# Conformer and stick-breaking attention layer on eight cores: the gate product of attention moves from VectorE to GpSimd

## The diff under test

The function that issues the gate moves from DVE's program to POOL's. The instruction, its operands, the two waits in front of it (for ACT's copy, `s_pvc`, and for the SiLU of `z`, `s_evA`) and the semaphore that it raises (`s_gate`) stay as they are. In POOL's program it stands behind the two differences of the same slot, where in DVE's it stood behind the two scans.

```diff
--- before.py
+++ after.py
@@ -539,8 +539,21 @@
                         bg_load(e, s, (tb - 8) // 4)
                 barrier(e, bk + 1)
 
+                def pool_gate(n):
+                    for u in SUPER.get(n, []):
+                        c, qb = SLOTS[2 * u]
+                        e.wait_ge(s_pvc, s * NSUP + u + 1)
+                        e.wait_ge(s_evA, EVA[s, "z", c, qb // 4])
+                        e.tensor_tensor(out=vrev3[:, qb:qb + 2, c * 128:(c + 1) * 128],
+                                        in0=pvs[u % NPV].rearrange("p (b t) -> p b t", b=2),
+                                        in1=szT[c % 2][:, qb * 128:(qb + 2) * 128].rearrange("p (b t) -> p b t", b=2),
+                                        op=ALU.mult).then_inc(s_gate, 1)
+
                 e.memset(PiX[0][:, :, 0:1], 1.0).then_inc(s_pix0, 1)
-                for n in range(NSL):
+                for n in range(N_END):
+                    if n >= NSL:
+                        pool_gate(n)
+                        continue
                     g = s * NSL + n
                     L = slot_len(n)
                     for i in range(NWS, 24 + NWS):
@@ -1033,20 +1047,7 @@
 
                 e.memset(czero, 0.0).then_inc(s_cz, 1)
                 e.wait_ge(s_cz, s + 1)
-                def dve_gate(n):
-                    for u in SUPER.get(n, []):
-                        c, qb = SLOTS[2 * u]
-                        e.wait_ge(s_pvc, s * NSUP + u + 1)
-                        e.wait_ge(s_evA, EVA[s, "z", c, qb // 4])
-                        e.tensor_tensor(out=vrev3[:, qb:qb + 2, c * 128:(c + 1) * 128],
-                                        in0=pvs[u % NPV].rearrange("p (b t) -> p b t", b=2),
-                                        in1=szT[c % 2][:, qb * 128:(qb + 2) * 128].rearrange("p (b t) -> p b t", b=2),
-                                        op=ALU.mult).then_inc(s_gate, 1)
-
-                for n in range(N_END):
-                    if n >= NSL:
-                        dve_gate(n)
-                        continue
+                for n in range(NSL):
                     g = s * NSL + n
                     L = slot_len(n)
                     zb = bass.AP(tensor=czero.tensor, offset=czero.offset, ap=[list(czero.ap[0]), [0, L]])
```

## What the kernel has to compute

```python
h = layer_norm(x)
q, k, v, z_sb, c_val, c_gate, z_cv, g_sb, g_cv = split(h @ w_in)      # nine blocks of 1024 columns
# attention: 16 heads of 64, SEQ 2048, strictly causal, s < t
logits = q @ k.T / 8
log_not_beta = where(mask, log_sigmoid(-logits), 0)
later = reverse_cumsum(log_not_beta) - log_not_beta
weights = where(mask, exp(log_sigmoid(logits) + later), 0)
o_sb = weights @ v
y_sb = (o_sb * silu(z_sb)) @ w_sb_proj                                # the product in brackets is the gate
u = silu(layer_norm(depthwise_conv(c_val * sigmoid(c_gate))))
y_cv = (u * silu(z_cv)) @ w_cv_proj
y = layer_norm(ALPHA * x + (sigmoid(g_sb) * y_sb + sigmoid(g_cv) * y_cv) @ w_out)
```

## Where the time went without the edit

| | us |
|---|---|
| median of 3 runs (2680.11 to 2860.98) | 2682.06 |
| the profiled execution's own time | 2682.69 |
| its span, slowest core (core 0) | 2681.0 |
| spans of the eight cores | 2654.2 to 2681.0 |
| busy in the span: DVE | 2100.8 (78%) |
| busy in the span: PE | 2014.9 (75%) |
| busy in the span: POOL | 1782.4 (66%) |
| busy in the span: ACT | 1203.5 (45%) |

### Its profile

The page is one execution under the profiler, slowest core; times in us unless marked ns, Lnnn a source line. Parts: engine busy times, 40 slices in busy tenths (PEclk is TensorE's granted clock), DMA queues, the critical chain, the costliest instruction groups (busy, mean ns, idle before and its releaser), DMA issues.

```text
span 2681.0 us, 40442 instructions; the slowest of 8 cores (2654.2 to 2681.0 us)
## 1 busy us (share of the span) xinstructions
PE 2014.9 (75%) x11517; PEld 949.5 (35%) x11720; DVE 2100.8 (78%) x1472; ACT 1203.5 (45%) x1707; POOL 1782.4 (66%) x1257
## 2 busy tenths in 40 slices
PE   4977767766776997669939777777677769956896
PEld 4433333333333443224414333333333334422342
DVE  4569999989996554648873899999899945556588
ACT  1655556645653233422236655555555613334122
POOL 1557887768775567527843778887778737674477
PEclk9988888878887998889969989988888989979898
DMA  5557997788776543565574678786888854444653
GB/s 120 103 83 139 154 146 122 133 142 139 123 149 122 90 92 57 115 190 155 165 191 71 118 131 156 144 143 119 134 140 147 159 93 76 98 77 104 196 184 123
DMA packets 764731, 344.67 MB, mean 129 GB/s; under 512 B 683076, under 2 KB 724036, under 8 KB 764518
## 3 DMA queue, kind: packets, MB, share of 16 engines
q1 hardware_dynamic: 621286, 258.18, 44.7%
q0 software_dynamic: 124800, 50.34, 16.6%
q10 hardware_dynamic: 18432, 33.56, 3.9%
HBM read 182.59 MB, written 58.72 MB: 90 GB/s over the span
## 4 chain that ended last, share of the span: by engine, by line
PE 48%; DVE 14%; issue 12%; DMA 8%; ACT 6%; SPq 6%; POOL 3%; POOLq 2%; DVEq 0%; ACTq 0%
PE po L631 13%; PE lg L631 11%; DVE U L1055 11%; DMA R<-U 5%; PE lg L796 4%; PE po L674 4%; SPq L487 3%; ACT U L889 3%; PE po L813 3%; PE po L740 3%; PE lg L704 3%; POOL U L562 2%; PE lg L770 2%; PE po L770 2%; SPq L467 2%
## 5 line engine op out<-in xcount | busy, mean ns | idle before, releaser
L1055 DVE TENSOR_TENSOR_SCAN U<-U,po 128x1536 f32<-128x1536 f32 (+15 forms) x512 | 1194.6, 2395 | 72.5 <-ACT U L889 72.3
L562 POOL TENSOR_TENSOR U<-U 128x1536 bf16<-128x1536 f32 (+15 forms) x512 | 1025.1, 2012 | 277.6 <-DVE U L1055 246.8
L889 ACT ACTIVATE U<-lg 128x1024 f32<-128x1024 f32 (+3 forms) x640 | 545.0, 899 | 44.9 <-POOL U L562 21.6
L631 PE MATMUL po<-hT,wsA 128*128 128x512 bf16 x1766 | 460.5, 411 | 33.2 <-ACT sg L952 15.9
L740 PE MATMUL po<-R 128*64 128x256 bf16 (+1 forms) x2304 | 180.5, 313 | 240.4 <-DMA R<-U 220.8
L631 PE MATMUL lg<-hT,wsA 128*128 128x512 bf16 x1215 | 287.1, 389 | 67.7 <-ACT sg L952 56.6
L704 PE MATMUL lg<-U 64*128 64x512 bf16 (+3 forms) x1280 | 224.0, 374 | 145.6 <-ACT U L889 142.6
L631 PEld LDWEIGHTS po<-hT,wsA 128*128 128x128 bf16 x1824 | 177.4, 104 | 262.7 <-issue 104.8
L631 PE MATMUL po<-hT,U 128*128 128x512 bf16 x971 | 254.3, 408 | 9.8 <-issue 9.4
L740 PEld LDWEIGHTS po<-R 128*64 128x64 bf16 x2304 | 149.4, 128 | 267.9 <-issue 266.5
L631 PEld LDWEIGHTS lg<-hT,wsA 128*128 128x128 bf16 x1248 | 122.9, 100 | 228.7 <-issue 95.7
(11 more groups left out here) (108 smaller groups left out, 2658.5 us busy)
## 6 DMA issues: line engine op xcount, KB each, us to landing
U<-x SPq DMA_DIRECT2D x64, 512.0 KB, 7.5
U<-gates SPq DMA_DIRECT2D x64, 512.0 KB, 4.0
wsA<-w_in POOLq DMA_DIRECT2D x96, 256.0 KB, 6.2
gates<-sg ACTq DMA_DIRECT2D x64, 256.0 KB, 3.3
gates<-R ACTq DMA_DIRECT2D x64, 256.0 KB, 3.2
y<-U SPq DMA_DIRECT2D x32, 512.0 KB, 6.3
U<-w_in POOLq DMA_DIRECT2D x8, 1024.0 KB, 11.7
R<-U SPq DMA_TRANSPOSE x512, 3.9
```

The lines of the kernel that those rows point to most:

```text
L562: e.tensor_tensor(out=wb[2 * n + hh], in0=PiX[n][:, hh, 0:L], in1=PiX[n][:, hh, 1:L + 1], op=ALU.subtract).then_inc(s_sub, 1)
L631: ins = e.matmul(out=acc, lhsT=wt[:, kc, :], rhs=rhs3[:, kc, t4 * 512:(t4 + 1) * 512], start=(kc == 0), stop=(kc == NCH - 1))
L889: e.activation(out=PiX[n][:, :, 1 + p_ * 512: 1 + p_ * 512 + m], in_=lg[nqk % 2][:, :].rearrange("p (h k) -> p h k", h=2)[:, :, 0:m], func ...
L1055: e.tensor_tensor_scan(out=PiX[n][:, hh, 1:L + 1], data0=PiX[n][:, hh, 1:L + 1], data1=zb, initial=1.0, op0=ALU.mult, op1=ALU.max).then_in ...
```

## Measured

The kernel now needs 0.73% less time.

| | before | after | ratio, with its 95% interval |
|---|---|---|---|
| first timing, median of 6 runs each | 2681.09 | 2683.72 | 0.9927 [0.9903, 0.9951] |
| second timing, median of 11 and 4 runs | 2683.94 | 2656.41 | 0.9895 [0.988, 0.991] |
| the profiled execution's own time | 2682.69 | 2655.23 | |
| attention of both sequences, mean of the 8 cores | 1431.2 | 1403.2 (second profile 1407.6) | |

The first median of the changed kernel can't be compared, because in three of its six runs the four cores of one die ran at a lower granted clock (0.77 to 0.87 instead of 0.90) and took longer, as happens to the kernel before too; the ratios leave such runs out. The change makes the kernel 0.7 to 1.05% faster, 20 to 28 us, where 1.3% or 36 us was forecast. Stages are taken between barriers. Nearly all of it lies in attention, which is 28.0 us shorter in the first profile and 23.6 in the second.

A forecast was written before the change was run, and what follows sets the result against it. DVE is nearly full in attention, but a ring of dependencies through transfers and sigmoids caps the gain: 46.4 - 3 - 7 - 0.7 = 35.7 us off 2682.7, forecast 2646 us, range 2614 to 2674.

The forecast's parts named there:

- The blocked gate: DVE's gate reads two SBUF operands and stands until POOL's instruction ends: 3.41 us in slot 4, 0.39 when meeting nothing.
- Slot 1 worthless: Of 5.9 us of gates in slot 1 only 0.62 returns, as slot 2's sigmoids are late; 5 us turn idle.
- The cap at slot 7: Gates of slots 4 and 6 total 3.65 us, but slot 7's sigmoids let its scan move only 3.13 us.
- the lead: Time from the end of a slot's sigmoids to the scan needing them; 3.23 us at slot 7 in the priced pass.
- The rule of the prediction: Ahead of slot 7, count the smaller of gate time and lead: 3.13 of 3.65 us in the priced pass.
- The first rival: All gate time except slot 1's returns, if slot 7's transfers get shorter too: 2615 us, chance 0.17.
- POOL falls behind DVE for a moment: Where a weight load comes ahead of slot 7, POOL lags: 0.5 us in six first-sequence passes, 3 us deducted.
- the transfers: DMA transfers packed into a shorter stretch, needing 181 GB/s, cost 0.5 us in each of 14 passes: 7 us deducted.
- The second rival: Transfers can't go faster at DMA share 0.98, so only gains ahead of slot 4 count: 2670 us, chance 0.22.
- the ring: Attention's dependency cycle: scan, differences, transfer, weights times values, next logits, sigmoid, scan; it limits how much gate time returns.

The follow-up runs named there:

- e4: Kernel before, gates still on DVE, but their second operand a column of zeros in PSUM instead of the SiLU of z; ratio 0.9921, attention 1403.0 us.
- e1: Kernel before with only the gates of slot 1 moved to POOL; ratio 1.0018, attention 3.7 us shorter.
- e6: Changed kernel with the weight loads of slots 4 and 7 moved to slot 0 of the next pass; ratio 0.982, 2631.5 us.
- e3: Changed kernel with the gate and its waits left out on every engine; ratio 0.9909, attention 1405.9 us.
- e5: Changed kernel with POOL's gates of slots 6, 8 and 11 issued behind the differences of slots 12, 13 and 14; ratio 0.9916, attention 1400.4 us.
- e9: e6 with the 1 MB load of the fifth pass also moved, from slot 9 to slot 0 of the sixth; ratio 0.9783.
- e2: Kernel before with only the gates of slots 4 and 6 moved to POOL; ratio 0.9994, attention 0.9 us shorter.

## Afterwards

### Why the prediction was right, and where it missed

**The blocked gate, right.** e4 shows that the two SBUF operands make the gate wait on DVE. Gates on POOL take 0.665 us, 0.72 was taken. That this came so near is partly luck: one of its two rows, POOL's 708 ns at 256 elements, held waits for DVE's gates and is 612 without them, though the prediction read it as a duration that nothing disturbs.

**Slot 1 worthless, right.** 5.17 us of idle time ahead of slot 2's scan after, 5 forecast; e1 measures 5.21 alone. The prediction calls this the whole group of long gates, but slot 4's gate of 3.41 us is of that group too.

**The cap at slot 7, right.** From the end of slot 3's scans to the scan of slot 7 it takes 2.27 us less, and the lead is down from 2.99 to 0.23 us. The rule of the prediction, the smaller of gates and lead, gives 2.75 us there as the mean of the cores; the half us that is missing is what slot 3's transfer lands later, 0.57 us. DVE's wait for sigmoids grew to 185 us where some 160 were forecast. The first rival, all of it returns for 2615 us, didn't come true. Its condition was the right one, though: in e6, where the transfers of slots 2 and 3 are short, the cap at slot 7 is gone, and another one stands at slot 9.

**"POOL falls behind DVE for a moment" and "the transfers", mis-sized.** They were two separate deductions, 3 and 7 us, 0.75 us for a regular pass on average. Gross 3.5 us and net 2.76 were forecast for a regular pass; measured are 86.38 - 84.23 = 2.15 us (1.90 in the second profile). So the deductions are 1.35 to 1.6 us a pass, twice what was put down. The 3.5 is of core 0 and the measured figure of all cores, but the same rule over all cores gives 3.6. The part that follows slot 7 shows it: from the end of its scans to the landing of its transfers 2.39 + 0.37 + 6.01 = 8.77 us before and 9.94 after, 1.17 more, of which 0.58 are POOL's and 0.59 the transfer's. The row that was taken to say that they could go faster, 210 GB/s at the end of the pass, didn't carry over: in the pass shown above the stretch has 169 GB/s.

**That the two could be added was wrong too.** e3 and e5 take POOL's part away wholly or in part, and the sum from scan to landing gets longer, not shorter (10.49 and 10.20 us). POOL hands over sooner, and the transfer stands in SP's queue for just so much longer. Both deductions were one: SP issues transfers in their order, and these are long because of the load beside them (e6).

**The second rival was true in part.** The transfers do hold some of the gain, though not by a DMA share that can't rise: it rose from 0.98 to 1.05. e6 names what makes them long.

**The core.** The sum was made on core 0, because it was the slowest. It had passes of 87.13 us where the mean of the cores was 86.38, and its attention became 42 us shorter, more than the 35.7 forecast; with passes of 84.04 us it is like the others afterwards, and core 5 ends last at 2653.7 us. By core 0 alone the deductions would look right: its passes got 3.09 and, in the second profile, 2.65 us shorter. The average core won 28.0 and 23.6 us. The time is that of the slowest of eight, and the slowest of one execution carries some bad luck that another core has the next time.

**What stays open.** In e6 the next pass still starts 1.98 us behind the differences of slot 11 on average, but that is the fifth pass with its 7.6 us; the others have 0.7 to 1.2, and in e9 the fifth has 1.1. So this is no general part of e6's missing gain. How much of that the new wait at slot 9 holds isn't known, as it was not taken away by itself. By which way one load makes the transfers beside it longer was not tested either.

### What to carry to other kernels

Price a move by the lead of whatever the next instruction waits for, place by place. Of 160 us of gates 24 to 28 came back, and the dearest ones, those of slot 1, were worth 4 us at most. Two engines that block each other are a matter of timing: moving a part of the blocked instructions lets the next one run into the block (e2), so undo the cause (e4: one operand elsewhere; the change: all gates away) and not one meeting. When the ring is closed by a transfer, look at what is issued beside it before looking at any engine: one line that moves two loads was worth as much as the whole change.

### What the runs showed of the hardware

A DVE product of 128 by 256 with one operand in PSUM takes 0.40 us beside a busy POOL; with both in SBUF it takes 0.39 us when it meets nothing and 5.60 us and, at the longest on core 0, 6.8 us when it meets POOL's differences. On POOL the same product of one float32 and one other operand takes 0.657 to 0.675 us, with scans on DVE all the while. A load of 256 KB issued by POOL beside the transposing transfers of a slot makes the second of them last 6.60 and 7.28 us (slots 7 and 3) instead of 3.84 and 4.33. And 85 us of additional work on POOL had no measurable price (e3), the next 171 us one of 68.
